# A hybrid decoder block with 32 experts: second expert weights issued from ScalarE's queue, mask preparation and bias loads reordered

**Trace summary.** One profiled execution on the slowest core, in us unless ns is written; L12 is line 12 of the kernel. 1 busy time (PEld: TensorE's weight loads), 2 busy tenths in 40 slices (PEclk: granted clock), 3 DMA queues, 4 the chain that ended last, 5 costly groups with the idle time before them and its releaser, 6 DMA issues.

```text
span 1450.2 us, 24014 instructions
## 1 busy us (share of the span) xinstructions
PE 1306.8 (90%) x9849; PEld 721.0 (50%) x9849; DVE 534.1 (37%) x1060; ACT 350.3 (24%) x639; POOL 193.2 (13%) x169
## 2 busy tenths in 40 slices
PE   6988989999999899999888999879988899889886
PEld 5977878887799733333332333223332333333332
DVE  7657675755356512223221222122221222213223
ACT  3644646555254411001000100001000010001001
POOL 2783563712020100000000000000000000000000
PEclk9999999999999799999999999999999999999999
DMA  5532322222279789999999999999999999999994
GB/s 169 155 117 81 96 61 88 62 78 70 66 246 371 274 344 407 412 424 425 428 425 425 423 427 425 426 423 425 426 426 425 425 426 426 426 425 425 427 425 172
DMA packets 92281, 457.70 MB, mean 316 GB/s; under 512 B 7451, under 2 KB 57731, under 8 KB 59411
## 3 DMA queue, kind: packets, MB, share of 16 engines
q1 hardware_dynamic: 91984, 456.13, 78.1%
q10 hardware_dynamic: 195, 0.05, 0.0%
HBM read 455.12 MB, written 1.05 MB: 315 GB/s over the span
## 4 chain that ended last, share of the span: by engine, by line
PE 45%; DMA 42%; DVE 7%; issue 2%; POOL 2%; ACT 1%; SPq 1%; PEldq 0%; DVEq 0%; ACTq 0%
DMA w1s<-in_expert_w_dram 40%; PE pair L2285 15%; PE bank L1779 5%; PE pair L1779 5%; PE bank L2328 4%; POOL w_lo L710 2%; DVE mT L1392 1%; PE bank L2248 1%; DMA work<-in_expert_b_dram 1%; DVE u L1214 1%; DMA wring<-in_w_out_dram 1%; PE bank L2281 1%; PE pair L1777 1%; DVE u L1208 1%; PE pair L1927 1%
## 5 line engine op out<-in xcount | busy, mean ns | idle before, releaser
L2285 PE MATMUL pair<-w1s,xg 128*64 128x512 f32 x2048 | 479.8, 603 | 76.6 <-DMA w1s<-in_expert_w_dram 67.2
L2285 PEld LDWEIGHTS pair<-w1s,xg 128*64 128x64 f32 x2048 | 140.4, 137 | 354.2 <-issue 255.9
L2328 PE MATMUL bank<-w2s,actT 128*64 128x512 f32 x1024 | 226.8, 596 | 0.0
L1621 DVE TENSOR_SCALAR ehot<-headones,same 128x128 fp32r<-128x128 f32 x33 | 9.5, 287 | 392.3 <-PE pair L2285 392.2
L710 POOL TENSOR_TENSOR w_lo<-wring,w_hi 128x512 fp32r<-128x512 f32 (+1 forms) x96 | 130.4, 1389 | 94.8 <-ACT w_hi L773 94.7
L2328 PEld LDWEIGHTS bank<-w2s,actT 128*64 128x64 f32 x1024 | 70.8, 137 | 139.7 <-issue 139.7
L1074 ACT ACTIVATE work<-work 128x512 f32<-128x512 f32 x32 | 20.2, 632 | 452.4 <-DVE work L1642 452.4
L1667 DVE TENSOR_TENSOR xs<-xs,pair 128x512 f32<-128x512 f32 x126 | 80.7, 682 | 117.4 <-PE pair L2371 114.1
L1632 DVE SCALAR_TENSOR_TENSOR eo_lo<-bank,slot_gate,eo_hi 128x512 fp32r<-128x512 f32 x32 | 24.0, 751 | 188.5 <-ACT eo_hi L1083 188.5
L1083 ACT ACTIVATE eo_hi<-bank,slot_gate 128x512 fp32r<-128x512 f32 x32 | 22.0, 687 | 284.5 <-PE bank L2328 284.5
L1779 PE MATMUL bank<-hT_hi,w_lo 128*128 128x256 f32 x184 | 53.0, 288 | 4.6 <-POOL w_lo L710 4.6
(11 more groups left out here) (519 smaller groups left out, 2049.6 us busy)
## 6 DMA issues: line engine op xcount, KB each, us to landing
w1s<-in_expert_w_dram SPq DMA_DIRECT2D x128, 2048.0 KB, 25.0
w2s<-in_expert_w_dram SPq DMA_DIRECT2D x124, 1024.0 KB, 23.2
wring<-in_w_in_dram SPq DMA_DIRECT2D x29, 1024.0 KB, 5.3
wring<-in_w_in_dram SPq DMA_DIRECT2D x8, 512.0 KB, 4.6
wring<-in_w_branch_a_dram SPq DMA_DIRECT2D x4, 1024.0 KB, 8.1
wring<-in_w_branch_b_dram SPq DMA_DIRECT2D x4, 1024.0 KB, 6.2
wring<-in_w_out_dram SPq DMA_DIRECT2D x4, 1024.0 KB, 7.8
w2s<-in_expert_w_dram SPq DMA_DIRECT2D x2, 2048.0 KB, 9.8
```

What stands on the lines that cost most here:

```text
L2285: last = pe.matmul(banks[1 + j // 2][64 * (j % 2):64 * (j % 2) + 64, :], x[:, k, :], w1s[:, k, 512 * j:512 * j + 512], start=False, stop=( ...
L2328: last = pe.matmul(banks[5][64 * dh:64 * dh + 64, :], actT[:, 2 * q + b, 64 * half:64 * half + 64], w2[:, f, 512 * dh:512 * dh + 512], sta ...
```

**Old kernel.**

| | before |
|---|---|
| time, median of 3 (lowest to highest) | 1454.64 us (1454.07 to 1454.69) |
| profiled execution: its time, its span | 1452.61 us, 1450.2 us |
| PE / DVE / ACT / POOL busy | 90% / 37% / 24% / 13% |
| read from HBM | 455.12 MB |
| chain that ended last | PE 45%, DMA 42% (w1s loads alone 40%), DVE 7% |
| w1s loads: number, size, median issue to landing | 128, 2048 KB, 25.0 us |
| w2s loads of 1024 KB: number, median issue to landing | 124, 23.2 us |
| idle of PE ahead of L2285 (matmuls by w1) | 76.6 us, of it 67.2 for DMA w1s |

**Reference program.**

```python
h = rms_norm(x, norm_mix_g)
x = x + hybrid_mixer(h, w_in, ...)      # GLA branch + RWKV-7 branch, gated, then w_out
h = rms_norm(x, norm_ffn_g)
# moe_ffn: top 4 of 32 experts for each token
logits = h @ router_w + router_b; gates = softmax(top4(logits))
for each expert e and its tokens:
    hid = t[tokens] @ w1[e] + b1[e]     # 1024 -> 2048, 8 MB of weights
    act = clamped_swiglu(hid)           # 2048 -> 1024
    out = act @ w2[e] + b2[e]           # 1024 -> 1024, 4 MB of weights
    y[tokens] += gate * out
x = x + y
return rms_norm(x, norm_final_g)
```

**Modification.** Three parts. (1) In DVE's program the preparation of the masks' bit planes 2 to 6 (`bits_apart(range(2, 7))`) comes behind the eight operations that compute `hT_lo`, where it came ahead of them; the PSUM bank of `par` is taken from the other set of banks. (2) SP issues the eight small bias loads ahead of the four w2 slabs of expert 0, where they came behind them. (3) Behind expert 0, SP issues no w2 slab. ACT issues all four slabs of w2 of expert i+1 in its own queue, in one go, after its last operation of expert i (the `eo_hi` copy, which waits for all w2 matmuls of expert i). So the explicit wait on `w2_used` is not needed. SP keeps the w1 loads in their old order.

```diff
-    order.extend([("hT", 0), ("hT", 1), ("par",), ("hT", 2), ("hT", 3)])
+    order.extend([("hT", 0), ("hT", 1)])
+    z(("par",))
+    order.extend([("hT", 2), ("hT", 3)])
...
+                if (kind, it) == ("wo", 3):
+                    ... the eight bias loads into b_raw ...
                 for slab in slabs_after.get(n, ()):
                     load_slab(0, slab)
...
-                if (kind, it) == ("wo", 3):
-                    ... the eight bias loads into b_raw ...
...
                 if not last:
                     for n in range(AHEAD // 2):
                         load_slab(i + 1, n)
-                for n in range(W1_SLABS, W1_SLABS + 4):
-                    load_slab(i, n)
...
             for n in range(AHEAD // 2):
-                load_slab(2, n)
-            for n in range(W1_SLABS, W1_SLABS + 4):
                 load_slab(2, n)
...
+            def load_second(i):
+
+                for k in range(4):
+                    act.dma_start(w2_pairs[:, k, :], w2_by_pair[bass.ds(i % E, 1), :, k, :].rearrange("a p c -> (a p) c")
+                                  ).then_inc(w2_in[k], 16)
...
             for at in range(UNROLL):
                 expert(at, at)
-            with act.Fori(1, E // UNROLL) as turn:
+                if at != 1:
+                    load_second(max(2, at + 1))
+            with act.Fori(1, E // UNROLL - 1) as turn:
                 for at in range(UNROLL):
                     expert(turn * UNROLL + at, at)
+                    load_second(turn * UNROLL + at + 1)
+            for at in range(UNROLL):
+                expert(E - UNROLL + at, at)
+                if at < UNROLL - 1:
+                    load_second(E - UNROLL + at + 1)
...
             drains(dve.tensor_copy(pcol[:, :], view(("par",), NROWS)), ("par",))
-            bits_apart(range(2, 7))
             for c in range(KD // 2):
                 ... the operations that write hT_lo ...
+            bits_apart(range(2, 7))
```

More of the change, by code:

```diff
@@ L579, in _ @@
                     sp.wait_ge(yB_ready, ITERS)
+                if (kind, it) == ("wo", 3):
+                    b1v = expert_b1[0].rearrange("e (b h c) -> h e b c", b=2, h=2)
+                    b2v = expert_b2[0].rearrange("e (h c) -> h e c", h=2)
+                    for part in range(4):
+                        r = slice(E * part, E * part + E)
+                        sp.dma_start(b_raw[r, 0:2, :], b1v[part // 2]).then_inc(bias_in, 16)
+                        sp.dma_start(b_raw[r, 2, :], b2v[part // 2]).then_inc(bias_in, 16)
                 for slab in slabs_after.get(n, ()):
@@ L1083, in expert @@
                 act.activation(eo_hi[:, :], banks[5][:, :], ACT.Copy, scale=slot_gate[:, 0:1]).then_inc(eo_hi_ready, 1)
+            w2_by_pair = expert_w2[0].rearrange("e (n p two) c -> e p n (two c)", p=P, two=2)
+            w2_pairs = w2s[:, :, :].rearrange("p (n two) c -> p n (two c)", two=2)
+            def load_second(i):
+                for k in range(4):
+                    act.dma_start(w2_pairs[:, k, :], w2_by_pair[bass.ds(i % E, 1), :, k, :].rearrange("a p c -> (a p) c")
+                                  ).then_inc(w2_in[k], 16)
             for part in range(GROUP):
@@ L1094, in _ @@
             with act.If(most > SLOTS):
-                with act.Fori(E // UNROLL, PASSES * E // UNROLL) as turn:
+                load_second(E)
+                with act.Fori(E // UNROLL, PASSES * E // UNROLL - 1) as turn:
                     for at in range(UNROLL):
                         expert(turn * UNROLL + at, at)
+                        load_second(turn * UNROLL + at + 1)
+                for at in range(UNROLL):
+                    expert(PASSES * E - UNROLL + at, at)
+                    if at < UNROLL - 1:
+                        load_second(PASSES * E - UNROLL + at + 1)
                 act.wait_ge(last_scattered, 2 * NT)
```

**Outcome.** Slower: a run takes 3.1% more time than it did.

| | before | after |
|---|---|---|
| time, median (lowest to highest) | 1454.66 us (1454.07 to 1455.47) | 1499.09 us (1497.65 to 1501.31) |
| span of the profiled execution | 1450.2 us | 1498.8 us |
| first matmul by w1 (expert 0) | 506.9 us | 495.5 us |
| idle of PE ahead of the w1 matmuls | 76.6 us | 18.8 us |
| idle of PE ahead of the w2 matmuls | 0.0 us | 93.9 us |

The ratio after to before is 1.0306, with a 95% interval of 1.0288 to 1.0324: 44 us slower. Two things happened, and the page shows both. The experts begin 11.4 us sooner; and from there to the end the kernel needs 60 us more (48.6 us of longer span and the 11.4 us).

The account below looks back on a forecast made before the run. The prediction took DVE to bound the start, waits for biases and residual sum the turn to the experts, and DMA the experts from about 600 us. −6 − 3.4 − 1 + 2 = −8.4 us gave 1446 us, range 1438 to 1453 us.

Parts of the forecast that it names:

- The masks behind hT_lo: At the start, where DVE holds up PE: moving the mask planes behind frees 7.5 us, of which 6 us count as saved.
- The biases sooner: At the turn to the experts: biases about 10 us sooner cut PE's 4.02 us wait to about 0.6 us; 3.4 us saved.
- The clock after the pause: Ten microseconds behind PE's wait at the turn to the experts: a shorter pause may spare some low clock (0.55); 1 us saved.
- The first request for w2, 2 us lost: Expert 2's w2, asked for at the end instead of during expert 0's w2 work, costs 2 us once.
- The last expert's w2 beside its w1: At the last expert: w2 now shares the engines with w1, but nothing is behind them; about 0.
- The rate of one expert, 12.6 MB in 29.6 us: Experts from about 600 us: DMA-bound at 425 GB/s; second queue moves no fewer bytes, so rate stays while a queue holds work.
- strongest rival: In the experts: sharing delays w1, engines run dry; 0.5 us in each of 30 costs 15 us, about 1459 us; slower: 0.08.

**Why the prediction was wrong.**

The forecast was 1446 us, from four terms; the kernel took 1499.09 us.

- **The masks behind hT_lo: right, a little too high.** Six microseconds were counted as saved. PE's first projection came 6.2 us sooner (23.7 to 17.5 us), of which 4.3 us were left at 445 us, seen by the issue of the same weight load.
- **The biases sooner: right.** 3.4 us were counted for the wait of ACT, and DVE behind it. The 7.15 us wait of ACT for the biases is gone, and the transposes that follow start 8.2 us sooner, 3.9 us beyond the 4.3 us brought along.
- **The clock after the pause: right in kind, too small.** 1 us was counted. From these transposes to the first expert matmul PE's granted clock was 0.74 and not 0.50, and the stretch fell from 15.3 to 12.1 us, by 3.1 us; some of that is the clock's, though other work in it moved too. Together the first expert matmul came 11.4 us sooner, against 10.4 us forecast; over the whole kernel, with w2 put back into SP's queue, these parts gained 14.5 us.
- **The first request for w2, 2 us lost: of the right size for what it described.** In one queue, asking for w2 only at the end of an expert costs 2.1 us over the whole kernel (1442.24 against 1440.14 us).
- **The last expert's w2 beside its w1, counted as about nothing: too small.** Before, the last weights landed as PE came to the last expert's w2 matmuls (1430.9 us); in the changed kernel the DMA engines had moved their last bytes by 1476 us and these matmuls began at 1479.3 us, as PE was behind by its waits. That is some 3 us.
- **The rate of one expert, 12.6 MB in 29.6 us, was to stay as long as one of the queues always holds work: the step that failed.** The condition did not hold. The steps behind it took for granted that w2 would get enough of the engines beside w1; the prediction never asked how two queues are shared. The packet counts show them served about one packet each in turn (315 and 306 in 16 us), and w1's packets are 16 KB where w2's are 8 KB: in that stretch, in which both had work, w1's queue moved 4.64 MB and w2's 2.16 MB. At a third of 425 GB/s, 142 GB/s, the 4.2 MB of w2 would take 29.5 us; in the expert looked at they took 30.2 us from the first request at 924.6 us. That the two agree so well is partly chance: w2 got a sixth of the bytes in the first 4 us, three quarters in the next 5, a third for 16, and its last 0.06 MB took 5 us more. PE left w2 about 25 us, to the 949.5 us at which it would have reached the fourth slab (944.1 + 5.4 us). So PE stood for 5.3 us, in the meantime w1 of the next expert landed in full, and then nothing was left to ask for: the rate fell to 49 GB/s until PE had finished w2. Over 1000 to 1300 us that makes 396 GB/s for 425.

**The main cause of the measured outcome** is thus that w2, moved into a second queue, lost its place in the order of need to w1 and got a third of the DMA rate while both queues had work, and that its requests, all at the end of an expert, left the queues dry once PE had stalled: 59 us lost (1499.09 us against 1440.14 us with w2 put back into SP's queue and the rest of the change kept), against 14.5 us gained by the masks and biases (1440.14 against 1454.69 us). It takes both halves: w2 in ACT's queue but asked for slab by slab took 1451.32 us, w2 in SP's queue but asked for at the end took 1442.24 us. PE's clock adds to it: the last eight w2 matmuls after a long wait took 3.7 us and not 1.9 us in 12 experts, and w2 was asked for only behind them, by an estimate some 20 of the 59 us; no run holds that apart. That it is the share, and not a second queue as such, is shown by the changed kernel with w1 in 8 KB packets: 1454.58 us, with 3.36 and 3.38 MB for the two queues in 16 us, and PE's idle time ahead of the w2 matmuls 3.1 us instead of 93.9 us.

The forecast named the way it went as its strongest rival, engines run dry once in each expert because of the sharing, but had w1 as the victim, priced it at 0.5 us an expert and gave everything slower a chance of 0.08. It was w2, and 59 us over 30 experts are 2 us each, though PE waited for w2 in only 13 of them. The number that would have told was in the kernel: the bytes of a packet follow from the slab's layout, 2 rows of 8 KB for w1 and of 4 KB for w2 in each partition.

The Trainium skill, "DMA: Bandwidth & Descriptors", section "Queues, rings and completion order", says that each DMA engine goes round-robin between the queues it has work for, a packet at a time. The trace agrees, by packets as the profile counts them: 315 against 306 in 16 us. Its section "Issuing engines are not separate DMA queues" says that DMAs started from several engines interleave on the same 16 DMA engines, and that this saves only the time to issue them. The trace agrees here too: 427 GB/s in all in the stretch in which both queues had work.

**What to carry to other kernels.**

One queue keeps transfers in the order in which they were asked for; a second queue gives that up, and in a stretch bound by DMA the order of the loads, and requests early enough to keep the engines busy, are what there is to win or lose. Before splitting loads over two queues, work out from the bytes of one packet of each what share each gets, and whether the smaller one lands before it is needed. A wait of a compute engine costs nothing in such a stretch until the queues are empty or the loads come to their end, so look at the DMA rate by slices first, and at who waits for what only then.

**What the runs showed of the hardware that was not expected.**

- Two hardware queues on the same 16 DMA engines share by packets and not by bytes: 16 KB against 8 KB gave 4.64 against 2.16 MB in 16 us. With 8 KB in both, the wait for the second queue's data went from 93.9 to 3.1 us.
- Alone, the queue with 8 KB packets is fast. From 961 to 967 us of the changed kernel, with w1's queue as good as empty, the DMA view by queue (packets, MB, share) has 2.51 MB, 418 GB/s:

```profile
q10 hardware_dynamic: 338, 2.51, 98.9%
q1 hardware_dynamic: 3, 0.05, 1.9%
```

- These rows also go with the way experts alternate: an expert in which PE stalls leaves its successor's w1 in place, so that the successor's w2 has the engines to itself at first and is in time. From one request of w2 to the next there are 34 us (924.6 to 958.7 us) and then 27 us (to 986.1 us).
- After 5.4 us without work PE ran eight w2 matmuls in 3.68 us, at a granted clock of 0.50; after 2.2 us without work it ran eight in 1.94 us.
- Expert weights loaded in 8 KB packets throughout ran at 421 GB/s, a mixture of 16 and 8 KB at up to 425 GB/s, with the engines' share at 1.01 in both.
